# Norms ahead of projections: weight block 0 split by VectorE, block 1 in the next stage, rows scaled by ScalarE

## Chip, cores and metric

One core of a Trainium2 chip runs the whole program. The metric is device time in microseconds (us) of one execution; a kernel's time is the median of its runs. TensorE (PE) multiplies, VectorE (DVE), ScalarE (ACT) and GpSimd (POOL) do the elementwise work, and SyncE (SP) issues most transfers.

## What is computed

Two transformer blocks, one after the other, on 512 tokens of width 1024 (16 further meta tokens in the first block), all in float32. Cut to its order:

```python
# first block
u = rms_norm(h, mix_norm_g)                  # norm1
h = h + mix(u @ w_in) @ w_out                # mLSTM and retention branches
h = h + expert_choice_ffn(rms_norm(h, ffn_norm_g), ...)     # norm2, router, 16 experts
x = rms_norm(h, final_norm_g)[meta:]         # final norm
# second block
u = rms_norm(x, norm_mix_w)                  # "second norm", same stage as the final norm
proj = u @ w_in_2                            # SSD, dilated attention, memory queries, gates
mkv = rms_norm(mem, mem_norm_w) @ w_mem_kv   # norm_mem
x = x + merged_branches @ w_out_2
hn = rms_norm(x, norm_ffn_w)                 # norm4
q = hn @ w_query                             # scores against sub_keys, top 16, experts
x = x + peer(hn, q, sub_keys, ...)
```

`rms_norm(t, w)` is `t * rsqrt(mean(t*t) + eps) * w`, row by row.

## The kernel before

**Split products.** A float32 product is formed of three: each operand is held as a high half (a copy rounded to the type that TensorE takes) and a low half (operand minus high half), and `split_matmul` (L303 to L305) adds high x high, high x low and low x high.

**Feed.** A projection is a list of weight blocks ("chunks" in the code) of up to 1024 x 256, each with a few jobs of TensorE. `Feed` runs it in numbered ticks, so that a projection can be spread over other stages. A block goes through a ring of two slots: SP loads the raw block (L503), ScalarE copies its high half (L583), POOL subtracts to get the low half (L595), TensorE multiplies. `split_tick` says in which tick a block is split: tick 0 for blocks 0 and 1, and for a later one the tick in which the block before it begins. The load of block c is issued in the tick in which block c - 2 is split, and waits on SP until the low half of block c - 2 is done. `take_out` lets ScalarE or VectorE fetch a job's result two banks later. Three projections start with `lead=1`: their tick 0 holds no job and is given to the norm ahead of them, so that their first blocks are loaded and split while the norm runs.

**normalise.** It serves norm1, norm2, norm4 and norm_mem. ScalarE sums the squares of each tile of 128 rows (L171); VectorE forms mean plus epsilon and the reciprocal (L197, L198); ScalarE takes the root (L176). In a loop over tiles VectorE scales the rows (L206, or L209 with the gain as a row), TensorE turns the tile (8 transposes, L263) into one of two buffers in PSUM, VectorE multiplies by the gain where that is a column (L219), ScalarE copies the high half (L182) and VectorE subtracts to get the low half (L221). With `prime=True` (norm1 and norm4) ScalarE splits blocks 0 and 1 right after the first tile's high half, and POOL follows. VectorE waits for all `loads` before anything else: in norm2 these are the gain and the router's weights, in norm4 the gain and the keys (1 MB). norm_mem stands in the middle of a projection and shares its engines with it.

**final_norms** applies two norms in one loop: step s handles the final norm of tile s (w = 0), the second norm of tile s - 1 (w = 1) and the high and low half of tile s - 2. SP issues tile 0, both gains, tiles 1 to 3, some constants and then blocks 0 and 1 of the next projection. VectorE waits for both gains at the start (semaphore `gains_in`). ScalarE splits blocks 0 and 1 at s = 2, POOL follows.

Each stage is a block of instruction streams, one for each engine, and ends with a barrier of all engines; on each engine the order is the written one. The stages after the three primed norms are the convolution of the first block (conv, first four jobs on block 0), the SSD projection (two jobs on each block; SP there begins with a store of x) and the query projection (two jobs on each block).

Of the kernel before, what the change touches and what calls it, by code (L numbers as in the profile page):

```python
# [129 lines left out]
def normalise(nc, name, x, tiles, gain_col, ident, xT, gain_row=None, kept=None, feed=None, prime=False, loads=(), ahead=None):  # L130
# [5 lines left out]
    with Stage(nc, name) as st:  # L136
# [10 lines left out]
        dve_order, loaded = st.sem("dve_order"), st.sem("loaded")  # L147
# [15 lines left out]
        with nc.Block() as block:  # L163

            @block.scalar
            def _(act):
                act.wait_ge(cleared, 1)
# [5 lines left out]
                if feed is not None:  # L173
                    feed.act(act, 0, n_tiles + 1)
                act.wait_ge(inverted, 1)
                act.activation(rstd[:, :], inv[:, :], ACT.Sqrt).then_inc(rooted, 1)  # L176
                for n in range(n_tiles if split else 0):
# [5 lines left out]
                    if prime and n == 0:  # L183
                        feed.act(act)
                    elif feed is not None:
                        feed.act(act, n + 1, n_tiles + 1)

            @block.vector
            def _(dve):
# [11 lines left out]
                def scale(n):  # L201
                    i, rows, _ = tiles[n]
                    if n >= 2 and kept is None:
                        dve.wait_ge(turn_done, n - 1)
                    if kept is None:
                        dve.tensor_scalar(row(n), x[:rows, i, :], rstd[:rows, n:n + 1], None,  # L206
                                          ALU.mult).then_inc(scale_done, 1)
                    else:
                        dve.scalar_tensor_tensor(row(n), x[:rows, i, :], rstd[:rows, n:n + 1],  # L209
                                                 gain_row[:rows, :], ALU.mult, ALU.mult).then_inc(scale_done, 1)  # L210
# [198 lines left out]
class Feed:  # L409
# [4 lines left out]
    def __init__(self, nc, st, name, chunks, banks=3, wide=256, k_max=KD, pause=(), lead=0):  # L414
        self.nc, self.chunks, self.banks = nc, chunks, banks
# [50 lines left out]
    def split_tick(self, c):  # L466
        if c < 2:
            return 0
# [1216 lines left out]
def first_block(nc, io, h, h_dram, ident, dbg=None):  # L1685
# [7 lines left out]
    with Stage(nc, "b1") as st:  # L1693
# [9 lines left out]
        with Stage(nc, "mix") as mx:  # L1703
# [93 lines left out]
            for name, chunks in parts:  # L1797
# [3 lines left out]
                        pause=[end["out_m"]], lead=1)  # L1801
# [46 lines left out]
        with Stage(nc, "moe") as s1:  # L1848
            ring = ExpertRing(io, s1)
            with Stage(nc, "routebuf") as s2:  # L1850
# [5 lines left out]
                          loads=[(gain_row[:, :], io["ffn_g_row"].partition_broadcast(P)),  # L1856
                                 (w_router[:, :, :], io["w_router"][0].rearrange("(k p) e -> p k e", p=P))],
# [549 lines left out]
def query_scores(nc, io, x, hn, hnT, ident, v, ix, late, table):  # L2407
# [6 lines left out]
    with Stage(nc, "query") as st:  # L2414
# [7 lines left out]
        def job(c):  # L2422
# [18 lines left out]
            def best(nc):  # L2441
                nc.vector.wait_ge(sc_taken, c + 1)
                rows = [(v[:, i, c, :], ix[:, i, c, :], sc[:, i, c, :]) for i in range(NT)]
                for n in range(5):
# [6 lines left out]
                                           for n in range(PEER_HEADS)], banks=2, lead=1)  # L2451
# [3 lines left out]
                  loads=[(gain_row[:, :], io["ffn_g_row_2"].partition_broadcast(P)),  # L2455
                         (keys[:, :, :], io["sub_keys"])])
# [595 lines left out]
def final_norms(nc, io, h_dram, x, others, ident, uT, feed):  # L3052


    with Stage(nc, "fin") as st:
# [7 lines left out]
        gains_in, others_in, cleared, dve_order = (  # L3063
            st.sem(s) for s in ("gains_in", "others_in", "cleared", "dve_order"))
# [478 lines left out]
```

## Time and profile before

| | |
|---|---|
| median of 3 runs | 4472.52 us (4462.92 to 4476.81) |
| profiled execution, its own time | 4467.19 us |
| its span in the profile | 4465.4 us |
| norm1 with its barriers | 10.38 to 44.97 us |
| final and second norm | 2151.82 to 2189.26 us |
| norm4 | 3141.93 to 3167.53 us |

Times in the rows are counted from the span's start. A row of the timeline gives start, duration, engine, line, operation, output and inputs, and in brackets the idle time before it and what ended it. An x with a number says how many instructions a row merges. POOL's spans are rough; the ends of matmuls are modelled.

### The profile page before, as it was taken

To read this page: it belongs to the slowest core of one execution; us is meant where nothing else is said; L and a number is where in the kernel's file an instruction comes from. 1 tells how busy PE (TensorE), PEld (TensorE's weight loads), DVE (VectorE), ACT (ScalarE), POOL (GpSimd) and SP (SyncE) were. 2 spreads that over 40 slices of the span, in tenths; PEclk is the share of its full clock that TensorE was granted. 3 is DMA by queue.
4 is the path that set the end of the run, shared out by engine and by line. 5 is a ranking of instruction groups with operands and counts; after the bars stand their busy time and mean duration, and the time that the engine had idled before them with its cause. 6 is when DMAs were issued, how large, how long until landed. Compare 5 with 4: busy or idle time off the path is not lost. (4 is left out here: it accounts for less than half of the span.)

```text
span 4465.4 us, 60079 instructions
## 1 busy us (share of the span) xinstructions
PE 4048.3 (91%) x22760; PEld 3242.0 (73%) x22760; DVE 3036.6 (68%) x3723; ACT 2273.1 (51%) x2924; POOL 1177.6 (26%) x558
## 2 busy tenths in 40 slices
PE   6897769999999999999689779789889999999999
PEld 6785646656566666666479777678788999988887
DVE  5254468888888888888546342254499877788885
ACT  3332146766666767776334235322236989433332
POOL 2121120001000000100222222132243555666672
PEclk9898879999999999999799889899899999999999
DMA  2222269999999999999333321232336899999995
GB/s 87 66 68 78 75 243 353 366 369 372 364 366 369 360 371 372 370 372 359 124 96 100 132 80 63 92 104 72 117 119 216 298 350 351 361 349 367 355 373 198
DMA packets 301372, 1082.32 MB, mean 242 GB/s; under 512 B 23570, under 2 KB 176402, under 8 KB 253048
## 3 DMA queue, kind: packets, MB, share of 16 engines
q1 hardware_dynamic: 260616, 936.49, 56.4%
q0 software_dynamic: 40560, 143.16, 8.7%
q8 instruction: 129, 2.11, 0.2%
q14 instruction: 67, 0.55, 0.0%
HBM read 1001.57 MB, written 77.97 MB: 242 GB/s over the span
## 5 line engine op out<-in xcount | busy, mean ns | idle before, releaser
L1605 ACT CAST moe_expert_high<-moe_expert_raw 128x2048 fp32r<-128x2048 f32 x570 | 973.4, 1759 | 384.6 <-DMA moe_expert_raw<-in_w_up_blocks 130.1
L1381 DVE TENSOR_TENSOR moe_expert_low<-moe_expert_raw,moe_expert_high 128x2048 fp32r<-128x2048 f32 x380 | 817.4, 2198 | 172.3 <-ACT moe_expert_high L1605 171.8
L2930 ACT CAST peer_high<-peerbuf_table_raw 128x1024 fp32r<-128x1024 f32 x256 | 256.0, 1050 | 462.7 <-PE peer_ps L2912 301.0
L1381 DVE TENSOR_TENSOR ffn_expert_low<-moe_expert_raw,moe_expert_high 128x2048 fp32r<-128x2048 f32 (+1 forms) x192 | 362.7, 1930 | 62.9 <-ACT moe_expert_high L1605 62.9
L1499 POOL DMA_INDIRECT scratch_h<-ffn_result,ffn_y_rows x16 | 50.3, 3144 | 1257.8 <-DVE ffn_result L1644 1257.8
L303 PE MATMUL peer_ps<-peerbuf_hnT_high,peer_high 128*128 128x384 f32 x1024 | 354.0, 346 | 20.4 <-POOL peer_low L2734 10.8
L305 PE MATMUL peer_ps<-peerbuf_hnT_low,peer_high 128*128 128x384 f32 x1024 | 344.5, 336 | 0.0
L304 PE MATMUL peer_ps<-peerbuf_hnT_high,peer_low 128*128 128x384 f32 x1024 | 344.5, 336 | 0.0
L2734 DVE TENSOR_TENSOR peer_low<-peerbuf_table_raw,peer_high 128x1024 fp32r<-128x1024 f32 x185 | 257.9, 1422 | 103.0 <-ACT peer_high L2930 101.5
L303 PE MATMUL ffn_up_p<-moe_expert_high,ffn_x_high 128*66 128x512 f32 (+1 forms) x768 | 288.3, 375 | 8.0 <-DVE ffn_expert_low L1381 6.4
L303 PE MATMUL ffn_gate_p<-moe_expert_high,ffn_x_high 128*66 128x512 f32 (+1 forms) x768 | 289.8, 377 | 3.1 <-DVE moe_expert_low L1381 1.6
L304 PE MATMUL ffn_gate_p<-moe_expert_high,ffn_x_low 128*66 128x512 f32 (+1 forms) x768 | 291.0, 379 | 0.0
L304 PE MATMUL ffn_up_p<-moe_expert_high,ffn_x_low 128*66 128x512 f32 (+1 forms) x768 | 289.1, 376 | 0.0
L303 PE MATMUL ffn_down_p<-moe_expert_high,ffn_t_high 128*66 128x512 f32 x704 | 280.0, 398 | 8.4 <-DVE moe_expert_low L1381 8.4
L304 PE MATMUL ffn_down_p<-moe_expert_high,ffn_t_low 128*66 128x512 f32 x704 | 276.4, 393 | 0.0
L2734 POOL TENSOR_TENSOR peer_low<-peerbuf_table_raw,peer_high 128x1024 fp32r<-128x1024 f32 x71 | 182.9, 2581 | 264.4 <-ACT peer_high L2930 264.3
L305 PE MATMUL ffn_down_p<-moe_expert_low,ffn_t_high 128*66 128x512 f32 x640 | 251.8, 393 | 0.0
L2912 PE MATMUL peer_ps<-peer_high,peerbuf_hnT_high 128*128 128x512 f32 x768 | 239.7, 393 | 8.6 <-ACT peer_gelu L2938 3.6
L305 PE MATMUL ffn_gate_p<-moe_expert_low,ffn_x_high 128*66 128x512 f32 (+1 forms) x640 | 239.4, 374 | 0.0
L2912 PE MATMUL peer_ps<-peer_low,peerbuf_hnT_high 128*128 128x512 f32 x768 | 238.6, 392 | 0.0
L2912 PE MATMUL peer_ps<-peer_high,peerbuf_hnT_low 128*128 128x512 f32 x768 | 238.0, 392 | 0.0
L303 PEld LDWEIGHTS peer_ps<-peerbuf_hnT_high,peer_high 128*128 128x128 f32 x1024 | 194.3, 190 | 21.9 <-ACT peer_high L2930 14.9
(544 smaller groups left out, 10450.6 us busy)
## 6 DMA issues: line engine op xcount, KB each, us to landing
moe_expert_raw<-in_w_gate_blocks SPq DMA_DIRECT2D x80, 2048.0 KB, 9.8
moe_expert_raw<-in_w_up_blocks SPq DMA_DIRECT2D x80, 2048.0 KB, 9.7
moe_expert_raw<-in_w_down_blocks SPq DMA_DIRECT2D x80, 2048.0 KB, 9.9
peerbuf_table_raw<-in_peer_down_t SPq DMA_DIRECT2D x64, 1024.0 KB
peerbuf_table_raw<-in_peer_up_t SPq DMA_DIRECT2D x64, 1024.0 KB
scratch_a<-peer_gelu SPq DMA_DIRECT2D x64, 384.0 KB
scratch_g<-peer_spread SPq DMA_DIRECT2D x24, 1024.0 KB
peer_spread<-scratch_g SPq DMA_DIRECT2D x16, 1536.0 KB, 12.1
```

What stands on the lines that cost most here:

```text
L303: pe.matmul(out, hi_l, hi_r, start=start, stop=False)
L304: pe.matmul(out, lo_l, hi_r, start=False, stop=False)
L305: return pe.matmul(out, hi_l, lo_r, start=False, stop=stop)
L1381: return engine.tensor_tensor(self.half_of(self.low, q, h), self.half_of(self.raw, q, h), self.half_of(self.high, q, h).bitcast(F32), ALU. ...
L1499: pool.indirect_dma_start(h_dram, bass.IndirectOffsetOnAxis(ap=y_rows[:, 0:1], axis=0), result[:, :], None, compute_op=ALU.add).then_inc(y ...
L1605: act.copy(half_of(high, q, h), half_of(raw, q, h)).then_inc(high_done, 1)
L2734: return engine.tensor_tensor(low[:, q % 2, cols], raw[:, q % PR_RAW, cols], high[:, q % 2, cols].bitcast(F32), ALU.subtract)
L2912: last = pe.matmul(ps[:, 2 * t + half, :], lhs, right[:, q % 2, cols], start=(b == 0 and j == 0 and c == 0 and right is high), stop=(b == ...
L2930: act.copy(high[:, q % 2, cols], raw[:, q % PR_RAW, cols]).then_inc(high_done, 1)
```

## The change

- `Feed` gets `dve_first`, set for the three primed projections. With it VectorE forms the low half of block 0 (`first_low`), in the norm, and block 1 is split in tick 1, in the stage after the norm; its low half stays with POOL. As the load of block 3 is bound to the splitting of block 1, it moves to tick 1 as well.
- In `normalise` without a gain row (norm1, norm_mem) ScalarE scales the rows in place of VectorE: two tiles after the root, each later one after the high half two tiles before it. With `prime`, ScalarE copies block 0 after these two scalings, ahead of the first high half; in norm4 right after the root.
- Keys (norm4) and router weights (norm2) become `late_loads`: their own semaphore, issued after the feed's loads, waited for by SP alone at the end of the stage.
- In `final_norms` each gain has its own semaphore, waited for at its first use; the second gain is issued after tile 1; ScalarE copies block 0 at s = 4 and VectorE subtracts at s = 5, ahead of the last tile's low half.

```diff
 def normalise(... loads=(), late_loads=(), ahead=None):
 # ScalarE
+                def scale_here(n):
+                    i, rows, _ = tiles[n]
+                    if n >= 2:
+                        act.wait_ge(turn_done, n - 1)
+                    act.activation(row(n), x[:rows, i, :], ACT.Copy, scale=rstd[:rows, n:n + 1]
+                                   ).then_inc(scale_done, 1)
...
-                if feed is not None:
+                if feed is not None and not prime:
                     feed.act(act, 0, n_tiles + 1)
                 act.wait_ge(inverted, 1)
                 act.activation(rstd[:, :], inv[:, :], ACT.Sqrt).then_inc(rooted, 1)
+                if kept is None:
+                    act.wait_ge(rooted, 1)
+                    scale_here(0)
+                    scale_here(1)
+                if prime:
+                    feed.act(act)
                 for n in range(n_tiles if split else 0):
...
                     act.copy(part(xT[0], n), to_split(n)).then_inc(high_done, 1)
-                    if prime and n == 0:
-                        feed.act(act)
-                    elif feed is not None:
+                    if kept is None and n + 2 < n_tiles:
+                        scale_here(n + 2)
+                    if feed is not None and not prime:
                         feed.act(act, n + 1, n_tiles + 1)
 # VectorE
-                scale(0)
+                if kept is not None:
+                    scale(0)
                 for n in range(n_tiles):
-                    if n + 1 < n_tiles:
+                    if kept is not None and n + 1 < n_tiles:
                         scale(n + 1)
+                    if prime and n == 0:
+                        feed.first_low(dve)
                     if xT is not None:
                         evacuate(n)
 # SP
                 if feed is not None:
                     feed.sp(sp)
+                for dst, src in late_loads:
+                    sp.dma_start(dst, src).then_inc(late_in, 16)
...
+                if late_loads:
+                    sp.wait_ge(late_in, 16 * len(late_loads))
 class Feed:
     def split_tick(self, c):
         if c < 2:
-            return 0
+            return c if self.dve_first else 0
...
+    def first_low(self, dve):
+        if self.dve_first:
+            dve.wait_ge(self.high_done, 1)
+            dve.tensor_tensor(self.slot_of(self.low, 0), self.slot_of(self.raw, 0),
+                              self.slot_of(self.high, 0).bitcast(F32), ALU.subtract).then_inc(self.low_done, 1)
     def pool(self, pool, r=0, rounds=1):
...
-                if t == self.split_tick(c):
+                if t == self.split_tick(c) and not (c == 0 and self.dve_first):
 # norm4 (norm2 alike, with the router's weights)
-                  loads=[(gain_row[:, :], io["ffn_g_row_2"].partition_broadcast(P)),
-                         (keys[:, :, :], io["sub_keys"])])
+                  loads=[(gain_row[:, :], io["ffn_g_row_2"].partition_broadcast(P))],
+                  late_loads=[(keys[:, :, :], io["sub_keys"])])
 def final_norms(...):
 # SP
-                sp.dma_start(gains[:, 0, :], io["final_g_row"].partition_broadcast(P)).then_inc(gains_in, 16)
-                sp.dma_start(gains[:, 1, :], io["mix_g_row_2"].partition_broadcast(P)).then_inc(gains_in, 16)
+                sp.dma_start(gains[:, 0, :], io["final_g_row"].partition_broadcast(P)).then_inc(gain_in[0], 16)
                 for i in range(1, NT):
+                    if i == 2:
+                        sp.dma_start(gains[:, 1, :], io["mix_g_row_2"].partition_broadcast(P)
+                                     ).then_inc(gain_in[1], 16)
                     sp.dma_start(x[:, i, :], h_dram[META + i * P:META + (i + 1) * P, :]).then_inc(x_in[i], 16)
 # ScalarE
-                    if s == 2:
+                    if s == NT:
                         feed.act(act)
 # VectorE
-                dve.wait_ge(gains_in, 32)
                 for s in range(NT + 2):
...
                             dve.wait_ge(rooted[w], i + 1)
+                            if i == 0:
+                                dve.wait_ge(gain_in[w], 16)
...
+                    if s == NT + 1:
+                        feed.first_low(dve)
                     if s >= 2:
                         dve.wait_ge(high_done, s - 1)
```

## Rows read from the trace of the kernel before

**Rows 1.** The page, part 1: busy us, share of the span, instructions

```profile
PE 4048.3 (91%) x22760; PEld 3242.0 (73%) x22760; DVE 3036.6 (68%) x3723; ACT 2273.1 (51%) x2924; POOL 1177.6 (26%) x558
```

**Rows 2.** Windows norm1, final norms, norm4: PE, PEld, DVE, ACT, POOL, clock, DMA

```profile
10.38:44.97 34.59, 8.65 (x41) 7.37 (x41) 19.88 (x21) 16.06 (x20) 9.96 (x2) 1.00 0.41 121
2151.82:2189.26 37.44, 7.87 (x33) 6.30 (x33) 21.67 (x29) 18.88 (x31) 9.95 (x2) 0.50 0.60 198
3141.93:3167.53 25.60, 6.58 (x33) 5.67 (x33) 11.04 (x11) 13.20 (x16) 10.49 (x2) 0.61 0.55 184
```

**Rows 3.** Timeline of norm1: VectorE, ScalarE and POOL

```profile
18.54 1.42 DVE L206 TENSOR_SCALAR norm_scaled<-top_h,norm_rstd 128x1024 f32<-128x1024 f32 x2 [1.12 <-ACT norm_rstd L176]
...
22.61 1.04 ACT L182 CAST mix_uT_high<-norm_gained 128x1024 fp32r<-128x1024 f32 x1 [4.11 <-DVE norm_gained L219]
23.56 3.70 ACT L583 CAST mix_proj_mix_high<-mix_proj_mix_raw 128x2048 fp32r<-128x2048 f32 x2
...
25.53 9.96 POOL L595 TENSOR_TENSOR mix_proj_mix_low<-mix_proj_mix_raw,mix_proj_mix_high 128x2048 fp32r<-128x2048 f32 x2 [25.08 <-ACT mix_proj_mix_high L583]
...
31.07 4.98 DVE L206 TENSOR_SCALAR norm_scaled<-top_h,norm_rstd 128x1024 f32<-128x1024 f32 x1
...
38.29 1.22 DVE L221 TENSOR_TENSOR mix_uT_low<-norm_gained,mix_uT_high 128x1024 fp32r<-128x1024 f32 x1 [1.11 <-ACT mix_uT_high L182]
...
44.20 0.29 DVE L221 TENSOR_TENSOR mix_uT_low<-norm_gained,mix_uT_high 128x128 fp32r<-128x128 f32 x1 [0.36 <-ACT mix_uT_high L182]
```

**Rows 4.** The page, costliest groups: busy us, mean ns of one, idle before, releaser

```profile
L1381 DVE TENSOR_TENSOR moe_expert_low<-moe_expert_raw,moe_expert_high 128x2048 fp32r<-128x2048 f32 x380 | 817.4, 2198 | 172.3 <-ACT moe_expert_high L1605 171.8
```

**Rows 5.** Timeline of the final norms: VectorE and ScalarE

```profile
2159.25 0.15 DVE L3120 TENSOR_SCALAR fin_ssq<-fin_ssq 128x1 f32<-128x1 f32 x1 [7.28 <-DMA fin_gains<-in_mix_g_row]
...
2160.47 1.06 ACT L3099 ACTIVATE fin_squares<-top_h 128x1024 f32<-128x1024 f32 x1 [0.63 <-DMA top_h<-scratch_h]
...
2172.09 1.06 ACT L3099 ACTIVATE fin_squares<-top_h 128x1024 f32<-128x1024 f32 x1
...
2173.89 2.18 DVE L3125 SCALAR_TENSOR_TENSOR top_h<-top_h,fin_rstd,fin_gains 128x1024 f32<-128x1024 f32 x1 [0.27 <-ACT fin_rstd L3102]
...
2176.61 4.91 DVE L3125 SCALAR_TENSOR_TENSOR fin_scaled<-top_h,fin_rstd,fin_gains 128x1024 f32<-128x1024 f32 x1 [0.27 <-ACT fin_rstd L3102]
...
2187.56 1.22 DVE L3130 TENSOR_TENSOR normed_uT_low<-fin_turned,normed_uT_high 128x1024 fp32r<-128x1024 f32 x1 [1.72 <-ACT normed_uT_high L3106]
```

**Rows 6.** Timeline of norm4: SP's block loads and VectorE

```profile
3142.80 45.10 SPq L503 DMA_DIRECT2D query_proj_query_raw<-in_peer_w_query  x5
...
3149.12 0.17 DVE L197 TENSOR_SCALAR norm_ssq<-norm_ssq 128x4 f32<-128x4 f32 x1 [7.04 <-DMA query_keys<-in_sub_keys]
...
3165.30 1.23 DVE L221 TENSOR_TENSOR peerbuf_hnT_low<-norm_turned,peerbuf_hnT_high 128x1024 fp32r<-128x1024 f32 x1 [2.04 <-ACT peerbuf_hnT_high L182]
```

**Rows 7.** DMA issues of norm4 (gain; block 0; block 2): KB, us to landing

```profile
query_gain_row<-in_ffn_g_row SPq DMA_DIRECT2D x1, 512.0 KB, 4.7
...
query_proj_query_raw<-in_peer_w_query SPq DMA_DIRECT2D x1, 1024.0 KB, 9.1
...
query_proj_query_raw<-in_peer_w_query SPq DMA_DIRECT2D x1, 1024.0 KB, 5.5
```

**Rows 8.** Timeline of TensorE in norm_mem

```profile
2870.76 0.43 PE L303 MATMUL merge_proj_br_out<-merge_proj_br_high,branches_dilS_high 128*128 128x256 f32 x1 [3.37 <-DVE merge_merged L3330]
```

**Rows 9.** Timelines of the stages behind the three norms: results and block 3's copy

```profile
58.33 0.38 ACT L1724 COPY conv_padded<-mix_proj_mix_out 128x264 f32<-128x264 f32 x1 [2.54 <-PE mix_proj_mix_out L305]
...
2203.15 0.81 DVE L3199 TENSOR_SCALAR ssdbuf_acc<-ssdbuf_proj_ssd_out,b_cols 128x512 f32<-128x512 f32 x1 [2.28 <-PE ssdbuf_proj_ssd_out L305]
...
2214.09 1.91 ACT L583 CAST ssdbuf_proj_ssd_high<-ssdbuf_proj_ssd_raw 128x2048 fp32r<-128x2048 f32 x1 [6.50 <-PE ssdbuf_proj_ssd_out L305]
...
3180.44 0.59 ACT L2426 COPY query_qT<-query_proj_query_out 128x512 f32<-128x512 f32 x1 [4.85 <-PE query_proj_query_out L305]
```

**Rows 10.** Window, SSD projection from 3 to 6 us: columns as in rows 2

```profile
2192.26:2195.26 3.00, 3.00 (x9) 2.27 (x9) 0.00 (x0) 0.00 (x0) 0.00 (x0) 0.53 0.82 350
```

More of the change, by code:

```diff
@@ L127, in _, with normalise @@
                 sp.wait_ge(landed, 16 * len(pairs))
-def normalise(nc, name, x, tiles, gain_col, ident, xT, gain_row=None, kept=None, feed=None, prime=False, loads=(), ahead=None):
+def normalise(nc, name, x, tiles, gain_col, ident, xT, gain_row=None, kept=None, feed=None, prime=False, loads=(), late_loads=(),
+              ahead=None):
     n_tiles = len(tiles)
@@ L146, in normalise @@
         scale_done, turn_done, evac_done = st.sem("scale_done"), st.sem("turn_done"), st.sem("evac_done")
-        dve_order, loaded = st.sem("dve_order"), st.sem("loaded")
+        dve_order, loaded, late_in = st.sem("dve_order"), st.sem("loaded"), st.sem("late_in")
         def turned_of(n):
@@ L202, in scale @@
                     i, rows, _ = tiles[n]
[L203 to L210, printed above, removed]
+                    dve.scalar_tensor_tensor(row(n), x[:rows, i, :], rstd[:rows, n:n + 1],
+                                             gain_row[:rows, :], ALU.mult, ALU.mult).then_inc(scale_done, 1)
                 def evacuate(n):
@@ L409, with __init__ @@
 class Feed:
-    def __init__(self, nc, st, name, chunks, banks=3, wide=256, k_max=KD, pause=(), lead=0):
-        self.nc, self.chunks, self.banks = nc, chunks, banks
+    def __init__(self, nc, st, name, chunks, banks=3, wide=256, k_max=KD, pause=(), lead=0, dve_first=False):
+        self.nc, self.chunks, self.banks, self.dve_first = nc, chunks, banks, dve_first
         self.jobs = [(c, job) for c, (_, _, js, *_) in enumerate(chunks) for job in js]
@@ L1800, in first_block @@
             feed = Feed(nc, mx, "proj_mix", [c for _, chunks in parts for c in chunks], banks=2,
-                        pause=[end["out_m"]], lead=1)
+                        pause=[end["out_m"]], lead=1, dve_first=True)
             feed.allot(1)
@@ L1855, in first_block @@
                 normalise(nc, "norm2", h, ALL_TILES, None, ident, uT, gain_row=gain_row, kept=u,
-                          loads=[(gain_row[:, :], io["ffn_g_row"].partition_broadcast(P)),
-                                 (w_router[:, :, :], io["w_router"][0].rearrange("(k p) e -> p k e", p=P))],
+                          loads=[(gain_row[:, :], io["ffn_g_row"].partition_broadcast(P))],
+                          late_loads=[(w_router[:, :, :], io["w_router"][0].rearrange("(k p) e -> p k e", p=P))],
                           ahead=ring.first_loads)
@@ L2450, in query_scores @@
         feed = Feed(nc, st, "proj_query", [(w_q[:, :, n * 256:(n + 1) * 256], hnT, [job(2 * n), job(2 * n + 1)])
-                                           for n in range(PEER_HEADS)], banks=2, lead=1)
+                                           for n in range(PEER_HEADS)], banks=2, lead=1, dve_first=True)
         ps_scores = st.ps("ps_scores", [P, 2, 512])
@@ L3062, in final_norms @@
         x_in = [st.sem(f"x_in{i}") for i in range(NT)]
-        gains_in, others_in, cleared, dve_order = (
-            st.sem(s) for s in ("gains_in", "others_in", "cleared", "dve_order"))
+        gain_in = [st.sem(f"gain_in{w}") for w in range(2)]
+        others_in, cleared, dve_order = (st.sem(s) for s in ("others_in", "cleared", "dve_order"))
         squared, inverted, rooted, scale_done = ([st.sem(f"{s}{w}") for w in range(2)] for s in (
@@ L3228, in second_block @@
                 chunks += [(w_cols(OFF_DQ + n * 256, 256), uT, kept_qkv(n)) for n in range(3 * DIL_W // 256)]
-                feed = Feed(nc, s1, "proj_ssd", chunks, lead=1)
+                feed = Feed(nc, s1, "proj_ssd", chunks, lead=1, dve_first=True)
                 n_xbc = XBC_TILES + 1
```

## Prediction

> **What bounds the kernel now.** I read the page first: TensorE is busy for 91% of the span [rows 1]. An average over many stages says little about the few that the change touches, so next come the stretches of three norms, each closed by a barrier: the first block's (34.6 us), the final and second norm together (37.4 us) and the one ahead of the queries (25.6 us). TensorE works for only 6.6 to 8.7 us in each of them [rows 2]. Nothing else runs beside these stages, so what one of them loses or gains arrives at the end of the kernel. They are 97.6 us of the 4465.4 us span.
>
> The timeline of each shows what holds it. In norm1, POOL forms the low halves of weight blocks 0 and 1 in 9.96 us; under it a row scaling of VectorE takes 4.98 us where two together take 1.42 us when POOL is silent [rows 3]. In the final norms two scalings of VectorE take 2.18 and 4.91 us under POOL, against 1.28 us elsewhere in the same loop; ScalarE's square waits behind both block copies until 2172.09; and the first VectorE step waits for the second gain [rows 5]. In norm4 the first step waits 7.04 us for the keys, which only the scores of the next stage use [rows 6].
>
> **The change, part by part.** S is the start of the projection stage after a norm.
>
> *norm1.* Its root is ready at 18.5, as now. ScalarE then scales two tiles and copies block 0; a ScalarE copy of 1024 columns takes 1.04 us and the next starts 0.95 us after it, and a block copy takes 1.9 us [rows 3]. So the block's high half is there at 18.5 + 2 x 0.95 + 1.9 = 22.4. VectorE's new subtraction of 2048 columns takes 2.2 us [rows 4]: 24.6. Each full tile is then a chain of gain 1.2, high copy 1.04 and low 1.22, some 3.5 us with hand-overs; the 16-row tile adds 0.9 [rows 3]. End: 24.6 + 4 x 3.5 + 0.9 = 39.5, against 44.5 now: **-5.0 us**. ScalarE's scalings of tiles 2 to 4 cost nothing, because ScalarE would wait for VectorE there (2.4 of each 3.5 us), and the transposes need their result only one tile later; without that cover each would cost 1.04 us, 3.1 together. Bounds -3.5 and -5.5.
>
> Here a rule speaks against the change. The rows: VectorE scales a tile in 0.71 us, ScalarE would need 1.04 us [rows 3]. The Trainium skill, Perfetto Trace Analysis, section Optimizing Scalar/DVE Operations, says that VectorE is the faster place where it has a performance mode, and that work should move to ScalarE only when VectorE is saturated. By that rule, with VectorE busy for 19.9 of 34.6 us, norm1 would lose 5 x 0.33 = 1.6 us. By the rows the saving counts by place: VectorE carries two of the three links of each tile's chain, and the scaling leaves that chain.
>
> *norm_mem* runs beside a projection, without a second engine on its path to relieve: TensorE waits there for VectorE's merge, 3.37 us [rows 8]. The first transposes start after a scaling of 1.04 instead of 0.71 us: **+0.3 us**, bounds 0 and +0.7.
>
> *Final norms.* Square 1 now waits for its tile until 2160.47, and the second gain arrived at 2159.2 [rows 5]; they change places in SP's queue, so the tile comes 1.2 us sooner. The second gain then comes at about 2160.5, before its first use at 2162.9. Walking the loop on: square 3 no longer stands behind two block copies, 2167.3 instead of 2172.1, 3.6 us more; the stalls of 0.9 and 3.6 us go; 0.5 us goes to VectorE, which is still in the low half of tile 0 when square 3 is done. The last scaling ends 8.8 us sooner, at 2175.7. Block 0 is now copied after tile 2's high half, 2175.6 to 2177.5, VectorE subtracts until 2179.7, and the last low half (1.2 us), which could have run at 2178.8, ends at 2180.9 against 2188.8. Sum: 8.8 - 0.9 = **-7.9 us**, bounds -5.5 (late tile, one more stall) and -9.
>
> *norm4.* The gain row lands 4.7 us after its issue at 3141.93 [rows 2, 7]: 3146.6 instead of 3149.1, the first step's start. Block 0's load takes the keys' place in the queue; the keys landed at 3149.1 and block 0 9.1 us after 3142.8, at 3151.9 [rows 6, 7], so I take 3149.1 for block 0, and 3151.9 as the late end. High half 3151.0, VectorE's low half 3153.3, then two rounds of low half and scaling (2.5 us each) and the last tile's transposes, copy and low half: end 3162.3 against 3166.5: **-4.2 us**, bounds -1.4 (block 0 late) and -5.
>
> The keys are now behind block 2's load on SP, which waits for block 0's low half. Issued at 3153.8 and sharing with block 2 (5.5 us [rows 7], and 2.8 us per further MB as between keys and block 0), they land at 3161.6, 0.7 us ahead of VectorE's end. SP waits for them before the barrier: nothing, or up to +1.5 us if they are late. norm2 gets the same split of waits, with the DMAs in the old order; its first step waits for ScalarE's squares, not for a load: 0.
>
> *Block 1 and SP.* In the next stage ScalarE copies block 1 first (1.9 us) and POOL subtracts in up to 4.98 us [rows 3]: ready at S + 7. It is needed when block 0's products are done: their last result is taken at S + 13.4, S + 13.9 and S + 12.9 [rows 9]. Hidden; uncovered it would cost up to 7 us a stage. Block 3's load moves from the norm to SP's first tick there, behind POOL's subtraction, and in the second block behind the store of x. Its high half comes at S + 25 [rows 9]; issued at S + 7 with 5.5 us for 1 MB, or 7 more behind the store, block 3 lands by S + 20. Hidden too. The separate root wait on ScalarE and the added semaphores: 0, inside hand-overs counted above.
>
> Sum: -5.0 - 7.9 - 4.2 + 0.3 = **-16.8 us**. The profiled execution took 4467.2 us, which gives 4450.4. The three runs have a median of 4472.5, 5.3 us above it; the forecast stands against the median: **4455.7 us**.
>
> **Rivals.**
>
> *Transfers pace two norms.* The order of issue is not the order of landing: norm4's block 0 still comes at 3151.9 (2.8 us back) and the final norms' tile 1 at 2160.5 (1.2 us back). For it: three transfers of 0.5 to 1 MB are in flight at once. Against: in both stages they landed one after another in the order of issue. Gain 12.8 us: 4459.7.
>
> *The clock takes it back.* The final norms, in which TensorE runs only transposes, lie at a granted clock of 0.50, the 1.2 GHz level [rows 2], and the projection behind them is still at 0.53 in its second 3 us [rows 10]. If the shorter norms leave this slow stretch twice as long in all three stages, each loses another 3 us: gain 8 us, 4464.5. Against: the transposes and the pause of some 3.5 us after them stay as they are; it may as well go the other way.
>
> *Block 1 late, slower than before.* POOL's subtraction in the next stage could be held up by VectorE. The Trainium skill, SBUF — State Buffer, section Who interferes with whom, says that the two exclude each other for a whole instruction where both read SBUF in this way, and whichever starts first wins; the stall of rows 3 agrees. From S + 13 on, TensorE waits. Should block 1 begin only once block 0's results are out, the wait is 7 us, and block 3, whose load waits for it, repeats it: 2 x 7 x 3 = 42 us, less 16.8, so 4498. Against: VectorE has next to nothing in SBUF until the results of block 0 come out, and S + 7 leaves 6 us of room.
>
> That the change does not do what it says is hardly possible: in all three stages POOL's only work was these two blocks, and both leave.
>
> **How the numbers follow.** 0.3% is 13.4 us, about what a measurement of this kernel can tell from no change; the three runs differ by 13.9 us. Forecast 0.62, transfers 0.23, clock 0.10, late block 0.05. The second and third fall within 0.3%, the fourth beyond: faster 0.62, same 0.33, slower 0.05. The forecast's bounds alone are -10 to -21, or 4452 to 4463; with the spread of the runs, up to 7 us either way, and the clock case, the range is 4444 to 4467. It leaves out the late block and the outer parts of the others.
>
> **What would show it.** Right: POOL silent in the three norms; one VectorE subtraction of 2048 columns in each, of 2.2 us; no scaling above 1.3 us; stretches of 29.6, 29.5 and 21.4 us; norm4's first step at 3146.6 less what was gained before; TensorE without a pause at block 1. Wrong: an idle TensorE some 13 us after S with POOL as its releaser, SP last at norm4's barrier, a norm_mem longer by over 1 us, or block 0's copy in norm4 waiting for its load past 7.2 us after the stage's start.

## The result, and the profile after

The changed kernel takes 4448.5 us, the kernel before 4470.1 us (medians of 6 runs each, taken together): a ratio of 0.9953 (0.9942 to 0.9964), faster by 0.47%. The profiled execution took 4452.5 us against 4467.2 before, 14.7 less; the medians differ by 21.6. The changed kernel's median lies 7.2 us below the forecast of 4455.7 us and inside the range, 4444 to 4467.

The page's first part and the windows of the three norms, in the columns of [rows 1, 2]:

```profile
PE 4052.6 (91%) x22760; PEld 3243.7 (73%) x22760; DVE 3015.8 (68%) x3719; ACT 2281.3 (51%) x2931; POOL 1166.2 (26%) x555
```

```profile
10.58:40.33 29.75, 8.56 (x40) 7.37 (x41) 12.76 (x17) 19.86 (x25) 0.00 (x0) 0.78 0.35 106
2151.68:2182.03 30.35, 7.88 (x33) 6.31 (x33) 19.25 (x30) 17.43 (x31) 0.00 (x0) 0.50 0.54 177
3134.65:3155.72 21.07, 7.62 (x33) 6.45 (x33) 12.28 (x12) 11.88 (x16) 0.00 (x0) 0.55 0.65 224
```

POOL, 10 us busy in each norm before, is silent in all three. They last 81.2 us instead of 97.6: -4.8 in norm1, -7.1 in the final norms, -4.5 in norm4, together -16.5 us. The page's first part shows nothing of this: TensorE is busy for 91% in both.

The timeline of norm1 after the change, ScalarE and VectorE (answers to [rows 3]):

```profile
18.74 2.19 ACT L172 ACTIVATE norm_scaled<-top_h,norm_rstd 128x1024 f32<-128x1024 f32 x2
20.84 1.88 ACT L598 CAST mix_proj_mix_high<-mix_proj_mix_raw 128x2048 fp32r<-128x2048 f32 x1
22.82 2.29 DVE L609 TENSOR_TENSOR mix_proj_mix_low<-mix_proj_mix_raw,mix_proj_mix_high 128x2048 fp32r<-128x2048 f32 x1 [5.21 <-ACT mix_proj_mix_high L598]
...
27.36 1.22 DVE L229 TENSOR_TENSOR mix_uT_low<-norm_gained,mix_uT_high 128x1024 fp32r<-128x1024 f32 x1 [1.11 <-ACT mix_uT_high L196]
...
30.83 1.22 DVE L229 TENSOR_TENSOR mix_uT_low<-norm_gained,mix_uT_high 128x1024 fp32r<-128x1024 f32 x1 [1.11 <-ACT mix_uT_high L196]
...
39.56 0.29 DVE L229 TENSOR_TENSOR mix_uT_low<-norm_gained,mix_uT_high 128x128 fp32r<-128x128 f32 x1 [0.36 <-ACT mix_uT_high L196]
```

VectorE now sits idle for 5.21 us until ScalarE, after two scalings, has copied block 0. Behind its subtraction a tile takes 3.47 us (27.36 to 30.83 between two low halves).

The timeline of the final norms (answers to [rows 5]):

```profile
2159.76 1.06 ACT L3123 ACTIVATE fin_squares<-top_h 128x1024 f32<-128x1024 f32 x1 [1.43 <-DMA top_h<-scratch_h]
...
2163.38 1.28 DVE L3150 SCALAR_TENSOR_TENSOR fin_scaled<-top_h,fin_rstd,fin_gains 128x1024 f32<-128x1024 f32 x1 [0.27 <-ACT fin_rstd L3126]
...
2174.72 1.28 DVE L3150 SCALAR_TENSOR_TENSOR fin_scaled<-top_h,fin_rstd,fin_gains 128x1024 f32<-128x1024 f32 x1 [0.27 <-ACT fin_rstd L3126]
...
2177.97 2.29 DVE L609 TENSOR_TENSOR ssdbuf_proj_ssd_low<-ssdbuf_proj_ssd_raw,ssdbuf_proj_ssd_high 128x2048 fp32r<-128x2048 f32 x1 [0.58 <-ACT ssdbuf_proj_ssd_high L598]
2180.18 1.22 DVE L3157 TENSOR_TENSOR normed_uT_low<-fin_turned,normed_uT_high 128x1024 fp32r<-128x1024 f32 x1
```

All scalings take 1.28 us, none 4.91. Tile 1 still starts the loop late: ScalarE waits for it until 2159.76. The second gain's first use, at 2163.38, waits for the root alone.

The timeline of norm4, VectorE, ScalarE and SP (answers to [rows 6]), and behind it the keys' row of the DMA issues, as in [rows 7]:

```profile
3139.20 0.17 DVE L211 TENSOR_SCALAR norm_ssq<-norm_ssq 128x4 f32<-128x4 f32 x1 [4.41 <-DMA query_gain_row<-in_ffn_g_row]
...
3141.97 1.90 ACT L598 CAST query_proj_query_high<-query_proj_query_raw 128x2048 fp32r<-128x2048 f32 x1 [1.36 <-DMA query_proj_query_raw<-in_peer_w_query]
...
3146.63 0.58 SPq L261 DMA_DIRECT2D query_keys<-in_sub_keys  x1
...
3154.02 1.23 DVE L229 TENSOR_TENSOR peerbuf_hnT_low<-norm_turned,peerbuf_hnT_high 128x1024 fp32r<-128x1024 f32 x1 [1.10 <-ACT peerbuf_hnT_high L196]
```

```profile
query_keys<-in_sub_keys SPq DMA_DIRECT2D x1, 1024.0 KB, 7.5
```

The first step waits 4.41 us for the gain instead of 7.04 for the keys. The keys land at 3146.63 + 7.5 = 3154.1, 1.1 us before VectorE's end at 3155.25.

Block 1, in the stage after norm1 (S = 40.33), in POOL's timeline; and TensorE's wait in norm_mem (answer to [rows 8]):

```profile
42.14 4.59 POOL L617 TENSOR_TENSOR mix_proj_mix_low<-mix_proj_mix_raw,mix_proj_mix_high 128x2048 fp32r<-128x2048 f32 x1 [41.68 <-ACT mix_proj_mix_high L598]
...
2863.74 0.55 PE L318 MATMUL merge_proj_br_out<-merge_proj_br_high,branches_dilS_high 128*128 128x256 f32 x1 [3.43 <-DVE merge_merged L3357]
```

Block 1's low half is there at S + 6.4, with no pause of TensorE when its first product comes.

### The profile page after: what moved, and what is told of

It is laid out like the page before. It is cut to its first block and busy times, and to the rows that moved or that the text cites. A ratio compares the mean times of both kernels' runs of the same rounds, so it can differ in the third digit from the quotient of the medians.

```text
span 4450.7 us, 60084 instructions
## 1 busy us (share of the span) xinstructions
PE 4052.6 (91%) x22760; PEld 3243.7 (73%) x22760; DVE 3015.8 (68%) x3719; ACT 2281.3 (51%) x2931; POOL 1166.2 (26%) x555
## 5 line engine op out<-in xcount | busy, mean ns | idle before, releaser
L1521 POOL DMA_INDIRECT scratch_h<-ffn_result,ffn_y_rows x16 | 60.3, 3767 | 1248.5 <-DVE ffn_result L1666 1248.5
## 6 DMA issues: line engine op xcount, KB each, us to landing
scratch_g<-peer_spread SPq DMA_DIRECT2D x24, 1024.0 KB, 13.4
peer_spread<-scratch_g SPq DMA_DIRECT2D x16, 1536.0 KB, 12.1
```

Of the source, the lines that this page charges most:

```text
L1521: pool.indirect_dma_start(h_dram, bass.IndirectOffsetOnAxis(ap=y_rows[:, 0:1], axis=0), result[:, :], None, compute_op=ALU.add).then_inc(y ...
```

## Experiments

All but e4 are edits of the changed kernel. The stage lengths come from each kernel's trace (first DMA issue of the norm to the next stage's first product). "By the stages" is the median of the kernel before, measured beside the edited one, plus what the three stages differ from its 97.6 us; for e6 the 7.5 us are added by which the stages behind the norms grew.

| kernel | norm1 | final | norm4 | sum | by the stages | measured | ratio (95%) |
|---|---|---|---|---|---|---|---|
| before | 34.59 | 37.44 | 25.60 | 97.6 | | 4470.1 | |
| changed | 29.75 | 30.35 | 21.07 | 81.2 | 4453.7 | 4448.5 | 0.9953 (0.9942-0.9964) |
| changed, again | 29.74 | 29.92 | 21.31 | 81.0 | 4452.0 | 4450.2 | 0.9958 (0.9946-0.9970) |
| e1 both blocks on POOL | 31.55 | 35.94 | 27.08 | 94.6 | 4465.2 | 4465.3 | 0.9990 (0.9980-1.0000) |
| e8 block 0 on POOL | 29.54 | 31.43 | 22.64 | 83.6 | 4454.2 | 4454.7 | 0.9968 (0.9953-0.9982) |
| e2 VectorE scales | 29.42 | 30.00 | 21.09 | 80.5 | 4451.1 | 4454.6 | 0.9969 (0.9958-0.9981) |
| e3 waits joined | 29.74 | 31.05 | 23.53 | 84.3 | 4454.9 | 4452.5 | 0.9963 (0.9949-0.9977) |
| e4 waits alone | 34.58 | 36.91 | 31.38 | 102.9 | 4473.9 | 4477.4 | 1.0018 (1.0009-1.0027) |
| e5 block 1 twice | 29.75 | 30.12 | 21.12 | 81.0 | 4452.0 | 4447.9 | 0.9950 (0.9933-0.9967) |
| e6 block 1 thrice | 29.75 | 30.00 | 21.22 | 81.0 | 4459.5 | 4458.8 | 0.9979 (0.9967-0.9992) |
| e9 delay of 5 us | 34.86 | 30.17 | 21.04 | 86.1 | 4457.3 | 4460.8 | 0.9982 (0.9973-0.9991) |
| e10 delay of 10 us | 39.91 | 29.92 | 21.14 | 91.0 | 4462.2 | 4463.8 | 0.9986 (0.9976-0.9996) |
| e12 scaling shared | 27.51 | 30.15 | 21.06 | 78.7 | 4450.0 | 4454.1 | 0.9964 (0.9951-0.9977) |
| e11 gain ahead | 22.91 | 30.09 | 21.26 | 74.3 | 4445.5 | 4449.0 | 0.9956 (0.9943-0.9969) |

An interval is 4 to 8 us to either side, and no kernel lies more than 5.1 us from what its stages give; the 13 deviations have both signs and a mean of +0.5 us. So the three stretches account for the time within what was measured; a part worth 3 us has to be read from its stage. Kernels measured together share the median of the kernel before: e9 to e12 all lie 1.5 to 4.1 us above what their stages give, the changed kernel lies below both times. A difference of 3 us between kernels that were not measured together is therefore not shown by their medians.

**e1: the blocks back on POOL.** `dve_first=True` is left out at the three places; the rest of the change stays.

> The changed kernel with one part undone: POOL again forms the low halves of blocks 0 and 1, both inside the norm, and VectorE none. Stage lengths of the changed kernel: norm1 29.75 us, final norms 30.35, norm4 21.07. Theory (POOL's work inside the norm was the price: it stalls VectorE's operations with two SBUF inputs, and the barrier waits for POOL itself): norm1 31 to 33, final norms 36 to 37 because POOL starts its 10 us only after ScalarE's late block copies, norm4 23 to 24; total about 10 us above the changed kernel. Rival (the row scaling and the split waits brought the gain, POOL was beside it): all three within 0.7 us of the changed kernel.

13.4 of the 16.5 us are gone again. The timelines of e1: ScalarE and VectorE in norm4, and POOL in the final norms:

```profile
2177.93 8.96 POOL L617 TENSOR_TENSOR ssdbuf_proj_ssd_low<-ssdbuf_proj_ssd_raw,ssdbuf_proj_ssd_high 128x2048 fp32r<-128x2048 f32 x2 [34.22 <-ACT ssdbuf_proj_ssd_high L598]
...
3149.49 1.90 ACT L598 CAST query_proj_query_high<-query_proj_query_raw 128x2048 fp32r<-128x2048 f32 x1 [0.80 <-DMA query_proj_query_raw<-in_peer_w_query]
3151.30 1.92 ACT L196 CAST peerbuf_hnT_high<-norm_turned 128x1024 fp32r<-128x1024 f32 x2
...
3153.56 5.27 DVE L217 SCALAR_TENSOR_TENSOR peerbuf_hn<-top_h,norm_rstd,query_gain_row 128x1024 f32<-128x1024 f32 x1
```

In the final norms POOL ends at 2186.9, after all others, and the barrier waits for it. In norm4 the first high half stands behind block 1, whose load comes late, and a scaling under POOL takes 5.27 us instead of 1.28. The keys come late too: issued at 3158.19, behind block 3's load, they land 7.6 us later, at 3165.8, and VectorE is done at 3165.55. So norm4 lost more than expected, 27.08 us against 23 to 24.

**e8: only block 0 back on POOL.** `first_low` does nothing and POOL takes block 0 in the norm; block 1 stays in the next stage.

```diff
     def first_low(self, dve):
-        if self.dve_first:
+        if False:
...
-                if t == self.split_tick(c) and not (c == 0 and self.dve_first):
+                if t == self.split_tick(c):
```

> The changed kernel, but POOL and not VectorE forms the low half of block 0 in the norm; block 1 stays in the next stage. Theory (moving block 1 out is the larger part, VectorE taking block 0 the smaller): norm1 29.5 to 30, because VectorE's first low half waits for POOL about as long as it would itself subtract; final norms about 32 (POOL's 5 us end 1.5 us later than VectorE's 2.2), norm4 about 22; sum 2 to 3 us above the changed kernel. Rival (VectorE taking block 0 is what counts): at least half of what POOL's two blocks cost comes back, 5 us or more in the sum.

The stages are 2.4 us longer. So of e1's 13.4 us, 11.0 are block 1 leaving the norms, with its copy and with block 3's load; VectorE's taking block 0 is the small part, and in norm1 it gains nothing.

**e2: VectorE scales the rows as before.** `scale_here` is not called, `scale` stands on VectorE as in the kernel before; all else is as changed.

> The changed kernel with the row scaling of norm1 and norm_mem back on VectorE. Theory (the scaling leaves a chain that VectorE carries): norm1 31.5 to 32 us instead of 29.75 (0.7 us for each of tiles 2 to 4, the first two no faster by more than 0.5), norm_mem 0.3 us shorter up to its first merge, the other norms unchanged. Rival (ScalarE is the slower place for the same work): norm1 28 to 28.5, because 5 x 0.33 us go.

norm1 is no longer than in the changed kernel: 29.42 against 29.75 us, neither the 31.5 to 32 of the theory nor the 28 to 28.5 of its rival. The timeline of norm1 in e2:

```profile
18.36 1.88 ACT L597 CAST mix_proj_mix_high<-mix_proj_mix_raw 128x2048 fp32r<-128x2048 f32 x1
...
20.28 2.29 DVE L608 TENSOR_TENSOR mix_proj_mix_low<-mix_proj_mix_raw,mix_proj_mix_high 128x2048 fp32r<-128x2048 f32 x1 [0.37 <-ACT mix_proj_mix_high L597]
...
24.82 1.23 DVE L229 TENSOR_TENSOR mix_uT_low<-norm_gained,mix_uT_high 128x1024 fp32r<-128x1024 f32 x1 [1.11 <-ACT mix_uT_high L192]
25.96 0.75 DVE L214 TENSOR_SCALAR norm_scaled<-top_h,norm_rstd 128x1024 f32<-128x1024 f32 x1
...
28.95 1.23 DVE L229 TENSOR_TENSOR mix_uT_low<-norm_gained,mix_uT_high 128x1024 fp32r<-128x1024 f32 x1 [1.11 <-ACT mix_uT_high L192]
```

Both sides of the trade are there. From one low half to the next VectorE takes 4.13 us (24.82 to 28.95) instead of 3.47, three times; but block 0 is copied right after the root, since VectorE's first two scalings run beside the copy, and VectorE's subtraction starts 2.3 us sooner, counted from the stage's start (9.95 us against 12.24). So the changed kernel saves 3 x 0.66 = 2.0 us and loses 2.3.

**e12 and e11: can both be had?** In e12 VectorE scales tiles 0 and 1, beside ScalarE's copy of block 0, and ScalarE the later ones. In e11, besides, VectorE applies the gain of tile n + 1 before the low half of tile n, the transposes wait for the gain instead of the low half, and ScalarE scales tile 2 right after its copy of block 0 and each later tile one step sooner.

```diff
 # e12, ScalarE
-                if kept is None:
-                    act.wait_ge(rooted, 1)
-                    scale_here(0)
-                    scale_here(1)
                 if prime:
                     feed.act(act)
...
 # e12, VectorE
+                scale(0)
                 for n in range(n_tiles):
-                    if kept is not None and n + 1 < n_tiles:
+                    if n + 1 < (n_tiles if kept is not None else 2):
                         scale(n + 1)
...
 # e11, besides: ScalarE, VectorE, TensorE
+                if kept is None and n_tiles > 2:
+                    act.wait_ge(rooted, 1)
+                    scale_here(2)
...
+                            if prime and n + 1 < n_tiles:
+                                apply_gain(n + 1)
...
-                        pe.wait_ge(evac_done, n - 1)
+                        pe.wait_ge(gain_done if kept is None and split else evac_done, n - 1)
```

> The changed kernel, but VectorE scales tiles 0 and 1 of norm1 and norm_mem, and ScalarE only tiles 2 to 4; ScalarE copies block 0 right after the root. Theory (in the changed kernel ScalarE's two first scalings hold back block 0's copy by 2 us, which eats what the later three give): norm1 27.0 to 27.6 us instead of 29.75. Rival (the scaling makes no difference wherever it is): 29.4 to 29.8.

> The same, and VectorE multiplies the next tile by the gain while ScalarE copies the high half of this one; the transposes wait for the gain and not for the low half, and ScalarE scales tile 2 right after block 0. Theory (each tile's chain leaves VectorE idle for 1.1 us): norm1 24 to 25 us, the other stages as in the changed kernel; total 5 us below the changed kernel, less whatever the mLSTM stage's clock gives back (0 to 7 us). Rival (transposes become the bound): norm1 26.5 or more.

norm1 falls to 27.51 us, as expected, and to 22.91, below the 24 to 25 that were expected. The timeline of norm1 in e11:

```profile
25.02 1.23 DVE L243 TENSOR_TENSOR mix_uT_low<-norm_gained,mix_uT_high 128x1024 fp32r<-128x1024 f32 x1
26.38 1.23 DVE L228 TENSOR_TENSOR norm_gained<-norm_turned,b_cols 128x1024 f32<-128x1024 f32 x1
27.52 1.22 DVE L243 TENSOR_TENSOR mix_uT_low<-norm_gained,mix_uT_high 128x1024 fp32r<-128x1024 f32 x1
```

VectorE now runs from one step into the next, 2.5 us a tile. The whole kernel isn't shown to be faster for it: 0.9956 of the kernel before, against 0.9958 and 0.9953 for the changed kernel, where the stages promised some 7 us less.

**e3: the waits joined again.** The keys go back into `loads`, and VectorE waits for both gains at the start, the second issued ahead of tile 1; the splitting stays as changed.

> The changed kernel with the waits as before: the keys are loaded ahead of the blocks and VectorE waits for them, both gains are waited for at the start and issued ahead of tile 1. Theory (the waits are worth 2.5 us and more in norm4, since the keys hold the first step and push back block 0, and some 0.7 us in the final norms): norm4 23.5 to 24.5 instead of 21.07, final norms 31 to 31.7 instead of 30.35, norm1 29.75 as in the changed kernel. Rival (the order of the transfers does not matter, block 0 lands at the same time): norm4 21 to 22, final norms 30.4.

norm4 is 2.5 us longer and the final norms 0.7, together 3.2 us; against the second trace of the changed kernel the final norms are 1.1 us longer. The medians, 4452.5 against 4448.5 and 4450.2, can't tell this from nothing.

**e4: the waits alone.** The kernel before, with only the keys as `late_loads` and a semaphore for each gain, in the new order (the router's weights stay in `loads`).

> The kernel before with one part of the change alone: keys as a late load, a semaphore for each gain, the second gain issued after tile 1. Theory (the parts lean on each other: SP issues the keys behind block 3's load, which without the later split of block 1 waits for POOL's second subtraction): keys issued some 22 us into norm4 and landing at 28 to 30, so norm4 is 29 to 31 us, longer than the 25.60 before; final norms 36.5 to 37 instead of 37.44. Rival (each wait is a gain by itself): norm4 23 us.

Alone, the new waits cost: norm4 lasts 31.38 us, 5.8 more than before. The timeline of norm4 in e4 (POOL, VectorE and SP), and the keys' row of its DMA issues:

```profile
3157.03 10.49 POOL L600 TENSOR_TENSOR query_proj_query_low<-query_proj_query_raw,query_proj_query_high 128x2048 fp32r<-128x2048 f32 x2 [30.09 <-ACT query_proj_query_high L588]
...
3166.33 1.22 DVE L222 TENSOR_TENSOR peerbuf_hnT_low<-norm_turned,peerbuf_hnT_high 128x1024 fp32r<-128x1024 f32 x1 [2.04 <-ACT peerbuf_hnT_high L183]
...
3167.97 0.58 SPq L251 DMA_DIRECT2D query_keys<-in_sub_keys  x1
```

```profile
query_keys<-in_sub_keys SPq DMA_DIRECT2D x1, 1024.0 KB, 7.6
```

The keys are queued behind block 3, whose load SP issues only when POOL has finished block 1, at 3167.5. They land at 3175.6; VectorE was done at 3167.55, 22.7 us after the stage's start where it was 24.6 before, and all engines wait for SP. The split wait pays only because block 1, and block 3 with it, has left the norm.

**e5 and e6: block 1 two and three times.** POOL repeats block 1's subtraction once and twice before it reports it.

```diff
+                    for r in range(1 if c == 1 and self.dve_first else 0):   # e6: 2
+                        pool.tensor_tensor(self.slot_of(self.low, c), self.slot_of(self.raw, c),
+                                           self.slot_of(self.high, c).bitcast(F32), ALU.subtract
+                                           ).then_inc(self.again, 1)
+                        pool.wait_ge(self.again, r + 1)
```

> The changed kernel, POOL forms the low half of block 1 twice. Theory (block 1 has some 6 us of room in the stage after the norm): ready at about S + 11, no stage changes, TensorE does not pause at block 1. Rival (block 1 is near the path): TensorE waits for POOL in at least one of the three stages, 2 us or more.

> The changed kernel, POOL forms the low half of block 1 three times. Theory: ready at about S + 15.8, TensorE pauses at block 1 for 2 to 4 us in each of the three stages, 6 to 10 us in all, with POOL as what it waited for. Rival (other work covers it, or block 3's later load adds a second pause): no pause, or two pauses a stage and over 15 us in all.

Twice costs nothing: its second subtraction ends at S + 11.1, and TensorE doesn't pause. Thrice, the timeline of e6 in the stage behind norm1 (S = 40.43; POOL's third subtraction and TensorE) shows the pause:

```profile
51.56 4.62 POOL L623 TENSOR_TENSOR mix_proj_mix_low<-mix_proj_mix_raw,mix_proj_mix_high 128x2048 fp32r<-128x2048 f32 x1
...
56.29 0.36 PE L318 MATMUL mix_proj_mix_out<-mix_uT_high,mix_proj_mix_high 128*128 128x264 f32 x1 [2.00 <-issue]
```

POOL ends at 56.18, and TensorE goes on at 56.29, 2.00 us after it ran out of work at S + 13.9. The view names "issue"; that the wait is POOL's shows in the two times. In the other two stages TensorE waits 2.63 and 2.44 us at the same place. Against the changed kernel the three stages behind the norms grow by 2.6, 2.2 and 2.7 us, 7.5 in all.

**again: the changed kernel once more.**

> The changed kernel once more. The first trace of it gains 16 us in the touched stages, gives 6 us back in the untouched mLSTM stage and gains 3.7 us more after the query stage; its total is 14.7 us below the one of before, while the medians differ by 21.6 us. Theory (the rest is the lottery of granted clock and of SBUF collisions in untouched stages): the touched stages agree within 0.3 us with the first trace, the untouched ones differ by several us in either direction. Rival (the change reaches into those stages): the mLSTM stage again gives back 5 to 7 us, and the stage after the queries again gains 3 to 4 us.

4450.2 us, a ratio of 0.9958 (0.9946 to 0.9970). The three stages last 81.0 us instead of 81.2, each within 0.5 us of the first trace. The untouched mLSTM stage (the part of the first block behind the convolution) is again longer than before, by 5.1 us where it was 5.9, as the rival has it.

**e9 and e10: norm1 prolonged.** 4 and 8 chained VectorE products of 128 x 1024 at the end of norm1, into a buffer that nothing reads afterwards.

```diff
+                if prime and kept is None:
+                    for _ in range(4):   # e10: 8
+                        order(dve.tensor_tensor(squares[:, 0, :], squares[:, 1, :], squares[:, 1, :], ALU.mult))
```

> The changed kernel with four chained VectorE multiplications at the end of norm1, some 5 us of pure delay, into a buffer that nothing reads. The mLSTM stage took 201.5 and 201.4 us in the two traces with the old norm1 and 204.3 to 208.4 in the eight with a shorter one, each with one more fall of the granted clock. Theory (only the moment at which that stage starts matters for the clock): with the start moved back to 157 us the mLSTM stage takes 201 to 202 us, so that 5 us of added work cost nothing or little in the total. Rival (something in the changed order of work, a block load or a split, makes the stage longer): it stays at 204 to 208 us and the total rises by 5.

> The changed kernel with eight such multiplications, some 10 us of delay, so that the mLSTM stage starts at 162 us. Theory (start moment and clock): its length is again another one, or 201 to 202, and not bound to the delay; total 4 to 10 us above the changed kernel. Rival (changed order of work): 204 to 208 us.

They were made for a puzzle in the trace. The mLSTM stage, which the change doesn't touch, takes 201.5 us before and 207.4 after. The windows at its end, first before, then after, then e9, in the columns of [rows 2]:

```profile
301.80:307.80 6.00, 4.39 (x27) 3.12 (x26) 4.78 (x15) 2.34 (x6) 0.79 (x1) 1.00 0.62 178
307.80:313.80 6.00, 6.00 (x53) 5.53 (x54) 3.59 (x14) 0.36 (x1) 0.00 (x0) 1.00 0.00 1
```

```profile
295.80:301.80 6.00, 4.42 (x26) 3.30 (x24) 5.76 (x15) 2.01 (x6) 1.84 (x1) 0.86 0.50 128
301.80:307.80 6.00, 6.00 (x25) 4.91 (x25) 0.83 (x9) 0.33 (x2) 0.00 (x0) 0.50 0.15 51
307.80:313.80 6.00, 6.00 (x43) 5.02 (x42) 2.83 (x7) 0.36 (x1) 0.00 (x0) 0.79 0.00 0
```

```profile
301.50:307.50 6.00, 5.28 (x21) 3.97 (x22) 3.64 (x14) 2.36 (x6) 0.00 (x0) 0.68 0.65 179
307.50:313.50 6.00, 6.00 (x27) 4.58 (x28) 2.98 (x13) 0.00 (x0) 0.00 (x0) 0.50 0.00 0
```

After the change the granted clock falls from 1.00 to 0.50, the 1.2 GHz level, at 300.1 us, 1.3 us after the start of 30 matmuls of 16 x 16, which take 8.07 us instead of 5.06. With e9 the stage starts at 157.5 us, between its starts before (157.8) and in e4 (157.3), which show no fall; yet its clock falls, and it takes 205.6 us. With e10 it takes 206.6. So the theory that only the moment of its start counts failed. Nor is one part of norm1's new order needed for the fall: the stage takes 208.4 us in e1, where POOL splits as before, and 204.9 in e2, where VectorE scales as before, and e12, with most of the new order, takes 203.2 without a fall in these windows. That the order as a whole plays no part is not shown. The cause stays open; a trace also speaks for one execution only (e9's took 4451.2 us, its median is 4460.8). In the medians no general loss shows: the kernels with a changed norm1 lie on both sides of what their stages give.

## Why the prediction was right, and where not

**norm1, -5.0: measured -4.8,** and step by step: high half of block 0 forecast 12.0 us after the start, measured 12.1; VectorE's subtraction 14.2 and 14.5; end 29.1 and 29.3.

**Why ScalarE's scaling helps: this step failed.** "By the rows the saving counts by place: VectorE carries two of the three links of each tile's chain, and the scaling leaves that chain." It does leave it, 0.66 us a tile, but the first two scalings went into another chain, ScalarE's copy of block 0, and e2 shows that this takes all of it back: 2.3 us lost there against 2.0 saved. I priced these two scalings in the sum (18.5 + 2 x 0.95 + 1.9) without asking what the sum would be with VectorE scaling. The size of the term held all the same, as the sum walked through the new order step by step; what failed is the reason for scaling on ScalarE. The rival, ScalarE as the slower place for the same work, was priced at 1.6 us of loss; the trace gives 0.3, by another mechanism. "ScalarE's scalings of tiles 2 to 4 cost nothing" held: e12 shows it without the first two, 1.9 us better than e2. The Trainium skill, Perfetto Trace Analysis, section Optimizing Scalar/DVE Operations, says that offloading some work to ScalarE may make sense if VectorE is saturated. Here it paid without that: VectorE was busy for 19.9 of 34.6 us [rows 2], and moving the three later scalings still saved 1.9 us (e12 against e2).

**Final norms, -7.9: measured -7.1.** The term that was mis-sized is tile 1: "the tile comes 1.2 us sooner". It came 0.6 us sooner, counted from the stage's start (8.08 us after it against 8.65). SP's rows with its load, first before (tile 1 is the first of three), then after:

```profile
2153.14 1.85 SPq L3083 DMA_DIRECT2D top_h<-scratch_h  x3
...
2152.53 0.43 SPq L3107 DMA_DIRECT2D top_h<-scratch_h  x1
```

Counted from the stage's start, the issue moved up by 0.5 us, and from issue to landing the tile took 7.2 us against 7.3. In all twelve traces with the new order it is there 7.6 to 8.1 us after the stage's start, 7.9 on average, in the two with the old order (before and e3) after 8.65 and 8.94: the place in the queue is worth some 0.9 us, and this trace shows the least of it. The missing 0.6 us stay to the end: VectorE forecast to end 29.1 us after the start, measured 29.7. Another 0.2 us lies between VectorE's end and the next stage's first product. So, in this trace, one half of the rival of paced transfers came true, worth half of the 1.2 us that it priced. Square 3, block 0's copy and the last low half followed the walk, 0.4 to 0.7 us late.

**norm4, -4.2: measured -4.5.** The first step came 4.6 us after the start (forecast 4.7), block 0's copy at 7.3, waiting for its load (forecast 7.2, the value chosen between 7.2 and 10.0; a copy that waits past 7.2 was named as a sign of being wrong, and by 0.1 us this one does), VectorE's end at 20.6 (forecast 20.4). The keys came 1.1 us ahead of VectorE instead of 0.7, and the next stage's first product came 0.5 us behind VectorE's end, where it was 1.0 before. e4 shows what the keys' place in SP's queue is worth: there their load stands behind block 3's, and norm4 is 5.8 us longer than before.

**norm_mem, +0.3.** TensorE waits 3.43 us instead of 3.37, and the time from the norm's first VectorE step to that product grew from 10.33 to 10.79 us: 0.5, inside the bounds of 0 and 0.7. In e2, e12 and e11, where VectorE scales both tiles of norm_mem, it is back at 10.32 to 10.39. norm2, forecast at 0, takes 18.40 us from its first load to the next stage's first product, before and after.

**Block 1, hidden.** Ready at S + 6.2 to 6.4 in the three stages (forecast S + 7), needed at S + 13.2 to 13.9, where TensorE ran out of work in e6. Block 3 is hidden too: in the first 50 us of the three stages TensorE shows no pause above 0.3 us. e5 and e6 bracket the room: a second subtraction fits, a third does not. The rival of a late block 1 needed one that begins only behind block 0's results; nothing holds it up to then.

**The clock at the start of the next stages.** The rival wanted 3 us lost in each. The windows of the changed kernel from 3 to 6 us after S, in the columns of [rows 2], behind norm1, the final norms and norm4:

```profile
43.33:46.33 3.00, 3.00 (x23) 3.00 (x23) 0.00 (x0) 0.38 (x1) 3.00 (x1) 0.87 0.00 0
...
2185.03:2188.03 3.00, 3.00 (x9) 2.31 (x9) 0.00 (x0) 0.00 (x0) 3.00 (x1) 0.56 1.08 446
...
3158.72:3161.72 3.00, 3.00 (x11) 2.35 (x11) 0.00 (x0) 0.00 (x0) 3.00 (x1) 0.71 0.00 0
```

They hold 23, 9 and 11 products; before, the same windows held 26, 9 [rows 10] and 13, at granted clocks of 1.00, 0.53 and 0.88. Three products of 0.12 us and two of 0.23 are 0.8 us late, not 9. The last result of block 0 says the same: it is taken at S + 13.7, 13.8 and 13.4, where [rows 9] give 13.4, 13.9 and 12.9.

**The sum.** 16.8 us were forecast; the stages gave 16.5, less 0.5 in norm_mem and some 0.8 at the starts of the next stages. Two sums of the prediction are slightly off: 18.5 + 2 x 0.95 + 1.9 is 22.3, not 22.4, and the four terms' best bounds add up to -19.5, not -21. The medians differ by 21.6 and, in the second comparison, 18.4 us; 4448.5 lies below the forecast's own bounds, 4452 to 4463, and only the spread of the runs, which the range adds, takes it in. What lies between is no part of the change that I could name: single stages that it doesn't touch differ from trace to trace of one kernel by as much (the last one, with the product-key experts, took 1185.2 and 1179.5 us in two traces of the changed kernel, 1188.6 before).

## What to carry to other kernels

When work moves from one engine to another, write down the chain that it leaves and the one that it enters: the row scaling left VectorE's and entered ScalarE's, which held up the same subtraction. A wait that is split off pays only if its transfer's place in the queue is early enough, so a change of waits and the change that empties the queue are judged together. And a stage between two barriers is where a few microseconds can be read, when the whole kernel's median is uncertain by five.

## What the runs showed of the hardware that was not expected

TensorE's granted clock fell to 0.50 in an untouched stage 250 us behind the edit, in the traces of all kernels with a changed norm1 but e12's, and the stage took 3 to 7 us longer; neither its start moment alone (e9) nor one part of norm1's order alone (e1, e2) explains it, and the cause is open.
